# Attention in a two-layer hybrid backbone: score maxima from rounded keys in 64-row tiles, and row sums from eight added tiles

### What does this kernel compute?

```python
def blocked_attention(q, k, v):
    B, T = q.shape[0], q.shape[1]
    nb = T // Q_BLOCK                       # blocks of 128 queries
    qb = q.reshape(B, nb, Q_BLOCK, ATT_KV_HEADS, ATT_GROUP, HEAD_DIM).transpose(1, 0, 2, 3, 4, 5)
    scale = HEAD_DIM ** -0.5

    def one_block(qblk):
        s = jnp.einsum('bqkgd,bskd->bkgqs', qblk, k).astype(jnp.float32) * scale
        p = jax.nn.softmax(s, axis=-1).astype(v.dtype)
        return jnp.einsum('bkgqs,bskd->bqkgd', p, v)
...
```

### What does the change do?

The score matmuls that serve the maxima take the rounded keys alone, 64 rows, without the remainders: even key tiles lie in rows 0 to 63 of `kst`, odd ones in rows 64 to 127, so one head's scores become two matmuls of 512 columns on the two halves of the rows and one of 128 columns. For that ScalarE copies each rounded key tile twice (into `kst2` and into its half of `kst`), in place of one copy of all keys later. GpSimd adds eight tiles of probabilities instead of four, seven additions in a step instead of three. The row sums then need only this sum and the ninth tile, and go with the ninth tile's values in one pass of four 32-column matmuls; `row_sums` goes. This pass stands after key tile 2 instead of 1, ScalarE's copies out after tile 2 instead of 1, and the transposes of the output after tile 4 instead of 3. The row sums are copied and transposed as 64 rows instead of 128. `SCORES_AT` and `PREP` stay.

```diff
-PASSES = 6
-FREED = (1, 1, 2, 2, 6, 6, 6, 5, 5)
+PASSES = 5
+FREED = (1, 1, 2, 2, 3, 3, 4, 4, 5)
+SUMS = NT - 2
...
+        def key_rows(n):
+            return slice(HD, P) if n % 2 and n < NT else slice(0, HD)
...
                     for h in range(HG):
-                        if nk > 1 and h < 3:
+                        if nk > 1:
                             added(h + 1)
                         if nn:
                             diagonal(G, g, h)
+                    for k in range(HG + 1, SUMS + 1) if nk > 1 else ():
+                        added(k)
...
-                    act.drain()
-                    for v in range(HKV):
-                        act.copy(kst2[0:HD, v], kst[0:HD, v])
...
-                    act.copy(kst[0:HD, :, n * P:(n + 1) * P], ps[0:HD, n % 4, 0:2 * P].rearrange("p (a b) -> p a b", b=P)).then_inc(S["k_hi"], 1)
+                    for dst in (kst2[0:HD], kst[key_rows(n)]):
+                        ins = act.copy(dst[:, :, n * P:(n + 1) * P], ps[0:HD, n % 4, 0:2 * P].rearrange("p (a b) -> p a b", b=P))
+                    ins.then_inc(S["k_hi"], 1)
...
-                    if j == 0:
+                    if pk == NT and j < NT - 1:
+                        act.wait_ge(S["sum_done"], START + A - SUMS + max(j, 1))
+                    elif j == 0:
                         act.wait_ge(S["sum_done"], START + A)
...
-                    act.copy(sm_s[:], ps[:, 6, :]).then_inc(S["sm_cp"], n)
+                    act.copy(sm_s[0:HD], ps[0:HD, 6, :]).then_inc(S["sm_cp"], n)
...
-                        if pk > 1 and j == min(1, nk - 1):
+                        if pk > 1 and j == min(2, nk - 1):
                             values_out(G - 1, B)
                             sums_out(G - 1, B)
...
-                    k0, w_ = (0, GRP) if nk == NT else (NT * P, P)
-                    for b in range(3 if nk == NT else 1):
-                        mm = pe.matmul(ps[:, bank + b, 0:w_], q_hi[:, g, h], kst[:, g, k0 + b * w_:k0 + (b + 1) * w_], start=True, stop=True)
-                    mm.then_inc(S["s_ps"], 1)
+                    tiles = kst[:, g, 0:NS * P].rearrange("p (a b c) -> p a b c", b=2, c=P)
+                    for b in range(2):
+                        a = key_rows(b)
+                        pe.matmul(ps[:, bank + b, :], q_hi[a, g, h], tiles[a, :, b], start=True, stop=True)
+                    a = key_rows(NS)
+                    pe.matmul(ps[:, bank + 2, 0:P], q_hi[a, g, h], kst[a, g, NS * P:NT * P], start=True, stop=True).then_inc(S["s_ps"], 1)
...
-                def ninth(G, E, g):
+                def ninth(G, E, A, g):
 
                     pe.wait_ge(S["ex_done"], START + E + NT)
                     pe.wait_ge(S["oy_done"], START + G)
-                    side(0, 32, 5, vst[:, g, 8, 0:32], pr[:, 8], False, True)
-                    side(32, 32, 5, vst[:, g, 8, 32:HD], pr[:, 8], False, True)
-                    side(64, 32, 6, ones[:, 0:32], pr[:, 7], True, False)
-                    side(96, 32, 6, ones[:, 0:32], pr[:, 8], True, False).then_inc(S["pv_done"], 1)
-
-                def row_sums(A, g):
-
-                    pe.wait_ge(S["sum_done"], START + A + 3)
+                    pe.wait_ge(S["sum_done"], START + A + SUMS)
                     side(0, 32, 6, ones[:, 0:32], psm[:, g], True, True)
-                    side(32, 32, 6, ones[:, 0:32], pr[:, 4], True, True)
-                    side(64, 32, 6, ones[:, 0:32], pr[:, 5], False, True)
-                    side(96, 32, 6, ones[:, 0:32], pr[:, 6], False, True).then_inc(S["pv_done"], 1)
+                    side(32, 32, 6, ones[:, 0:32], pr[:, 8], True, True)
+                    side(64, 32, 5, vst[:, g, 8, 0:32], pr[:, 8], False, True)
+                    side(96, 32, 5, vst[:, g, 8, 32:HD], pr[:, 8], False, True).then_inc(S["pv_done"], 1)
...
-                        mm = pe.transpose(ps[:, 6, h * P:(h + 1) * P], sm_s[:, h * P:(h + 1) * P], ident[:])
+                        mm = pe.transpose(ps[:, 6, h * P:h * P + HD], sm_s[0:HD, h * P:(h + 1) * P], ident[0:HD, 0:HD])
...
                             pairs(G - 1, e1, 1 - g, 3)
-                            ninth(G - 1, e1, 1 - g)
-                            row_sums(a1, 1 - g)
-                        if pk > 1 and j == min(3, nk - 1):
+                        if pk > 1 and j == min(2, nk - 1):
+                            ninth(G - 1, e1, a1, 1 - g)
+                        if pk > 1 and j == min(4, nk - 1):
                             if nn:
                                 pe.wait_ge(S["q_lo_done"], START + G + 2)
                             outputs_T(G - 1)
```

More of the change, by code:

```diff
@@ L64 @@
 PREP = ((0, 1), (), (2,), ())
-PASSES = 6
-FREED = (1, 1, 2, 2, 6, 6, 6, 5, 5)
+PASSES = 5
+FREED = (1, 1, 2, 2, 3, 3, 4, 4, 5)
+SUMS = NT - 2
 N_P = 2 * NS * PASSES + 2
-N_A = 2 * NS * 3
+N_A = 2 * NS * SUMS
 START = 8
@@ L454, in counts @@
                 return (NG * L + 2 * NS + g, N_E * L + 2 * NS * NT + g, N_P * L + 2 * NS * PASSES,
-                        N_A * L + 2 * NS * 3)
+                        N_A * L + 2 * NS * SUMS)
             return (NG * L + 2 * t + g, N_E * L + 2 * NT * t + NT * g, N_P * L + 2 * PASSES * t + PASSES * g,
-                    N_A * L + 6 * t + 3 * g)
+                    N_A * L + 2 * SUMS * t + SUMS * g)
         def walk(eng, L, step, between=None):
@@ L998, in values_out @@
                     act.wait_ge(S["ot_ps"], START + G + 1 - n)
-                    act.wait_ge(S["pv_done"], START + B - 1)
+                    act.wait_ge(S["pv_done"], START + B)
                     act.copy(o_s[:], ps[:, 5, :]).then_inc(S["o_cp"], n)
@@ L1503, in keys_lo @@
                     dve.wait_ge(S["k_hi"], 10 * L + n + 1)
-                    dve.tensor_tensor(kst[HD:P, :, c], ps[0:HD, n % 4, 0:2 * P].rearrange("p (a b) -> p a b", b=P),
-                                      kst[0:HD, :, c].bitcast(F32), ALU.subtract).then_inc(S["k_lo"], 1)
+                    low_rows = slice(0, HD) if key_rows(n).start else slice(HD, P)
+                    dve.tensor_tensor(kst[low_rows, :, c], ps[0:HD, n % 4, 0:2 * P].rearrange("p (a b) -> p a b", b=P),
+                                      kst2[0:HD, :, c].bitcast(F32), ALU.subtract).then_inc(S["k_lo"], 1)
                 for n in range(2):
@@ L1534, in maximum @@
                     dve.wait_ge(S["s_ps"], START + HG * G + h + 1)
-                    i_ = ps[:, bank:bank + 3, 0:GRP] if nk == NT else ps[:, 0:1, 0:P]
+                    i_ = ps[:, bank:bank + 3, :].rearrange("p a b -> p (a b)")[:, 0:NT * P].unsqueeze(1) if nk == NT else ps[:, 0:1, 0:P]
                     dve.tensor_reduce(nm[:, g, h:h + 1], i_, AX.XY, ALU.max, negate=True).then_inc(S["mx_done"], 1)
@@ L1549, in outputs @@
                     o3 = zq[:, t, g * 256:g * 256 + 256].rearrange("p (a b) -> p a b", b=HD)
-                    s4 = ps[:, 6, :].rearrange("p (a b c) -> p a b c", b=4, c=32)[:, :, :, 0]
+                    s4 = ps[:, 6, :].rearrange("p (a b c) -> p a b c", b=4, c=32)[:, :, 0:2, 0]
                     dve.tensor_reduce(rinv[:, 0], s4, AX.X, ALU.add)
@@ L2092, in pairs @@
                     pe.wait_ge(S["ex_done"], START + E + 2 * i + 2)
-                    side(0, HD, 5, vst[:, g, 2 * i], pr[:, 2 * i], i == 0, False)
-                    side(HD, HD, 5, vst[:, g, 2 * i + 1], pr[:, 2 * i + 1], i == 0, i == 3).then_inc(S["pv_done"], 1)
-                def ninth(G, E, g):
+                    side(0, HD, 5, vst[:, g, 2 * i], pr[:, 2 * i], i == 0, i == 3)
+                    side(HD, HD, 5, vst[:, g, 2 * i + 1], pr[:, 2 * i + 1], i == 0, False).then_inc(S["pv_done"], 1)
+                def ninth(G, E, A, g):
                     pe.wait_ge(S["ex_done"], START + E + NT)
                     pe.wait_ge(S["oy_done"], START + G)
-                    side(0, 32, 5, vst[:, g, 8, 0:32], pr[:, 8], False, True)
-                    side(32, 32, 5, vst[:, g, 8, 32:HD], pr[:, 8], False, True)
-                    side(64, 32, 6, ones[:, 0:32], pr[:, 7], True, False)
-                    side(96, 32, 6, ones[:, 0:32], pr[:, 8], True, False).then_inc(S["pv_done"], 1)
-                def row_sums(A, g):
-                    pe.wait_ge(S["sum_done"], START + A + 3)
+                    pe.wait_ge(S["sum_done"], START + A + SUMS)
                     side(0, 32, 6, ones[:, 0:32], psm[:, g], True, True)
-                    side(32, 32, 6, ones[:, 0:32], pr[:, 4], True, True)
-                    side(64, 32, 6, ones[:, 0:32], pr[:, 5], False, True)
-                    side(96, 32, 6, ones[:, 0:32], pr[:, 6], False, True).then_inc(S["pv_done"], 1)
+                    side(32, 32, 6, ones[:, 0:32], pr[:, 8], True, True)
+                    side(64, 32, 5, vst[:, g, 8, 0:32], pr[:, 8], False, True)
+                    side(96, 32, 5, vst[:, g, 8, 32:HD], pr[:, 8], False, True).then_inc(S["pv_done"], 1)
                 def values_last(G, E):
@@ L2120, in values_last @@
```

(9 more changed lines are left out.)

### What does the profiler show before the change?

One profiled execution on the slowest core, in us unless ns is written; L12 is line 12 of the kernel. 1 busy time (PEld: TensorE's weight loads), 2 busy tenths in 40 slices (PEclk: granted clock), 3 DMA queues, 4 the chain that ended last, 5 costly groups with the idle time before them and its releaser, 6 DMA issues.

```text
span 3171.0 us, 43665 instructions
## 1 busy us (share of the span) xinstructions
PE 3022.0 (95%) x16241; PEld 2527.9 (80%) x16241; DVE 1921.2 (61%) x3490; ACT 994.5 (31%) x1914; POOL 402.7 (13%) x581
## 2 busy tenths in 40 slices
PE   5999979999899999999979998999989999999998
PEld 4788855568898999988968887555779998899997
DVE  4437677754766777667474577677456444544447
ACT  3212335444412222122353233445262221222212
POOL 1002333321000000000030033434010000000002
PEclk7999989999999999999989999999999999999999
DMA  5431220002222233222121012100211111101112
GB/s 223 157 116 40 72 90 0 0 27 70 80 67 74 87 94 106 67 73 87 54 94 59 31 49 78 44 0 14 84 41 41 53 41 40 54 30 51 44 37 73
DMA packets 93846, 201.46 MB, mean 64 GB/s; under 512 B 12432, under 2 KB 13088, under 8 KB 93024
## 3 DMA queue, kind: packets, MB, share of 16 engines
q1 hardware_dynamic: 78240, 151.76, 14.7%
q0 software_dynamic: 15424, 47.25, 4.4%
HBM read 181.88 MB, written 17.08 MB: 63 GB/s over the span
## 4 chain that ended last, share of the span: by engine, by line
PE 62%; issue 24%; DVE 6%; DMA 2%; ACT 2%; DVEq 1%; POOL 1%; ACTq 1%; POOLq 0%; SPq 0%
PE ps L1866 14%; PE ps L1870 14%; PE ps L1869 14%; PE ps L2086 6%; PE ps L2057 3%; PE ps L2076 2%; PE ps L2077 2%; DVE nm L1536 2%; DMA w_raw<-in_w_slots 1%; PE ps L1984 1%; DVE w_lo L509 1%; DMA modw<-in_w_mod 1%; PE ps L1979 1%; DMA w_raw<-in_m_slots 1%; PE ps L1848 1%
## 5 line engine op out<-in xcount | busy, mean ns | idle before, releaser
L1866 PE MATMUL ps<-hi,w_hi 128*128 128x384 f32 x1584 | 536.2, 339 | 21.2 <-DVEq L447 9.9
L1869 PE MATMUL ps<-lo,w_hi 128*128 128x384 f32 x1584 | 534.1, 337 | 0.0
L1870 PE MATMUL ps<-hi,w_lo 128*128 128x384 f32 x1584 | 534.0, 337 | 0.0
L504 ACT CAST w_hi<-w_raw 128x512 fp32r<-128x512 f32 x368 | 215.0, 619 | 728.1 <-PE ps L1866 680.5
L1866 PE MATMUL ps<-w_hi,hi 128*128 128x512 f32 (+1 forms) x1008 | 388.5, 385 | 4.9 <-ACT stg L832 3.0
L1870 PE MATMUL ps<-w_hi,lo 128*128 128x512 f32 (+1 forms) x1008 | 380.3, 377 | 0.0
L1869 PE MATMUL ps<-w_lo,hi 128*128 128x512 f32 (+1 forms) x1008 | 380.1, 377 | 0.0
L1695 DVE TENSOR_TENSOR ps<-ps,gate 128x512 f32<-128x512 f32 x288 | 201.0, 698 | 240.3 <-PE ps L1870 240.1
L1866 PE MATMUL ps<-w_hi,f_hi 128*128 128x512 f32 x864 | 336.6, 390 | 0.0
L1870 PE MATMUL ps<-w_hi,f_lo 128*128 128x512 f32 x864 | 336.5, 389 | 0.0
L1869 PE MATMUL ps<-w_lo,f_hi 128*128 128x512 f32 x864 | 336.4, 389 | 0.0
(11 more groups left out here) (311 smaller groups left out, 4809.7 us busy)
## 6 DMA issues: line engine op xcount, KB each, us to landing
w_raw<-in_w_slots SPq DMA_DIRECT2D x368, 256.0 KB, 3.2
w_raw<-in_m_slots SPq DMA_DIRECT2D x160, 256.0 KB, 2.9
out<-xr POOLq DMA_DIRECT2D x18, 512.0 KB, 3.2
modw<-in_w_mod SPq DMA_DIRECT2D x4, 2048.0 KB, 15.9
acc<-in_x_in SPq DMA_DIRECT2D x3, 1536.0 KB, 22.4
zq_dram<-stg POOLq DMA_DIRECT2D x18, 256.0 KB, 2.4
xr<-in_x_in POOLq DMA_DIRECT2D x2, 2304.0 KB, 9.3
xr<-out POOLq DMA_DIRECT2D x2, 2304.0 KB, 9.7
```

The source lines that it names most:

```text
L504: act.copy(w_hi[:, j, :], w_raw[:, j % RAW, :]).then_inc(S["w_hi_done"], 1)
L1866: mm = pe.matmul(out, a_hi, b_hi, start=first, stop=False)
L1869: pe.matmul(out, a_hi, b_lo, start=False, stop=False)
L1870: return pe.matmul(out, a_lo, b_hi, start=False, stop=last)
```

### What were the times without the change?

| | |
|---|---|
| median of 3 runs | 3178.14 us (3174.45 to 3179.07) |
| profiled execution | 3172.86 us, span 3171.0 us, mean granted clock 0.974 |
| TensorE matmuls | 3022.0 us busy, 95% of the span |
| VectorE | 1921.2 us, 61% |
| ScalarE | 994.5 us, 31% |
| GpSimd | 402.7 us, 13% |
| stretch of the second layer's attention, 1990 to 2235 us | TensorE 238.80, VectorE 168.05, ScalarE 123.27, GpSimd 91.50 of 245 us |

### What did the forecast say?

A TensorE-VectorE loop through the queries' transposes and both maxima was taken to set the 14.44 us step. +0.3 us a step (+9 us over about 29 full steps) plus 1 us at layer ends gave 3188 us, range 3172 to 3206.

### Did it help?

The edit hardly moved the run time (+0.43%).

The changed kernel takes 3189.27 us (median of 6 runs, 3185.89 to 3191.31) where the kernel before, run beside it, took 3176.04 us (3170.1 to 3179.07). The ratio is 1.0043, 95% interval 1.0031 to 1.0054: slower by 13 us, inside the stated range and on the side that was forecast.

A forecast was written before the change was run, and what follows sets the result against it.

The forecast's parts named there:

- TensorE's savings turn into waiting: Steady attention step, ahead of the third head's scores: TensorE work removed there becomes waiting; at most about 0.1 us is gained.
- the moved output transposes cost 0.6 us a step: Output transposes move from ahead of the third head's scores to after them, entering the loop: +0.6 us a step.
- net +0.3 us a step: Steady step's sum: +0.6 for output transposes, -0.1 ahead of the wait, -0.2 for 64-row tiles; about +9 us over 29 steps.
- the 64-row tiles save 0.1 us for each of two heads: Third and fourth heads' scores, about 0.6 us each, behind the second-maximum wait: 64-row tiles save 0.1 us for each.
- GpSimd has room for four more additions: Each step: four more additions of 1.29 us; all seven take 9.0 of 14.4 us, leaving room for the four diagonals.
- 1 us in all for the ends of both layers and the second key copies: At layer ends row sums wait for the last additions; with the second key copies, 1 us is added.
- The opposite case: Half-height tiles fully side by side, 0.35 us per head, shorter sum transposes 0.3 us: -0.5 us a step, about 3164 us; faster 0.17.

### Why the prediction of a slower kernel held, and where its sum was off

**The main cause.** The change made the kernel 0.43% slower for two reasons of about equal size. In the steady steps it moved TensorE's work from where TensorE waits for a maximum to where it does not: with the ninth tile's pass, ScalarE's copies out and the output's transposes put back to their places the steady step fell from 14.64 to 14.28 us and the kernel from 1.0043 to 1.0020 of the time before. At the end of each layer GpSimd's additional additions held up VectorE: with these cut to 8 columns the last full step fell from 17.68 to 14.26 us and the kernel to 1.0023. With both undone it took 0.9994 (0.9983 to 1.0004), the same as before in sum but not step by step: in the second layer the steady step was 0.23 us shorter than before the change and the last full step 1.1 us, while the first full step was 0.6 us and the two short ones 2.2 us longer.

**That TensorE's savings turn into waiting: right in the main, with the gain too small.** The prediction said that a loop over the queries' transposes, the first and the second maximum sets the step, and that work removed ahead of the third head's scores buys at most 0.1 us. TensorE's busy time in 160 us of steady steps fell from 159.09 to 149.51 us, and the steady step rose from 14.49 to 14.64 us. But from the transposed queries to the third head's scores the time fell by 0.30 us (7.36 to 7.06 us on average). The prediction held the distance of the two maxima fixed at 3.56 us and looked for the gain ahead of the first, in 0.19 us that are VectorE's idle time there; these stayed at 0.19 us. It was the distance that shrank, from 3.57 to 3.32 us on average: the second head's scores had started 2.73 us after the first maximum (2109.77 to 2112.50) and now start 1.41 us after it (2119.03 to 2120.44).

**That the moved output transposes cost 0.6 us a step: too large.** The prediction took the row's duration, 0.6 us for four transposes. These overlap with what follows; the next matmul started 0.35 us after them (2124.89 to 2125.24). With the pass, the copies and the transposes all put back and the late additions cut, the time from the third head's scores to the next transposed queries fell from 7.60 to 7.21 us, so the move cost 0.39 us; the whole step fell by 0.36 us with the places alone put back. Put back by themselves the transposes gave only 0.03 us a step (14.61 us). The copy that feeds them was late, as the ninth tile's pass had been moved too, behind the wait for the first maximum; and the queries' transposes then waited for VectorE, whose copy of the queries took 1.21 us. The prediction's net +0.3 us a step was 0.15 in the trace.

**That the 64-row tiles save 0.1 us for each of two heads: about right in sum, not where it was put.** With the scores 128 rows high again the step was 14.79 us, so the tiles save 0.15 us a step in all, but only 0.07 us of it behind the wait for the second maximum, where the prediction put its 0.2 us. The fourth head's scores took 0.49 us up to the next matmul's start (2126.93 to 2127.42), before 0.61 us (2117.28 to 2117.89); but the score matmul ahead of them took 0.32 us up to their start (2126.61 to 2126.93), before 0.23 us (2117.05 to 2117.28). The page "TensorEngine Tiling (Array Packing)" of the Trainium skill, under Tiling Modes, Key Properties, says that a change of tiling mode drains TensorE. The trace agrees as far as the matmul ahead of the change takes 0.09 us more, though no run here takes the drain apart from other parts of it.

**That GpSimd has room for four more additions: right for the steady step, wrong at the end of the layer.** All seven fit into the period: with four of them cut to 8 columns the steady step was 14.64 us, unchanged. What the prediction left out is what GpSimd does to VectorE. Four subtractions of weight tiles, both inputs in SBUF, took 5.76 us beside the additions, 2.49 us before and 2.50 us with the additions cut. That made the last maxima late, and TensorE waited 2.37 us for the diagonal, the matrix that GpSimd makes of each maximum. The prediction allowed 1 us in all for the ends of both layers and the second key copies; each last full step alone grew by 3.0 us. The page "SBUF — State Buffer" of the Trainium skill, under "Who interferes with whom", states that a VectorE instruction with two SBUF inputs contends with a GpSimd instruction that reads SBUF, and that one with at most one such input, outside the two-port modes, does not. The traces agree: the subtractions were stretched, while the maxima, which read PSUM, took 1.36 us before and after. By that rule the question to put to the trace would have been which two-input VectorE work stands where the new additions go, and whether it is on the chain there. The copy of the queries, which has one input in SBUF, was stretched as well, from 0.33 to 1.22 us; in which mode it ran no run here shows.

**What hit the time.** 3188 us was forecast and 3189.27 measured, but that they agree so closely is luck: the forecast was +10 us on 3178.14 us, and measured were +13 us on 3176.04 us. There was too much in the steady steps (about +9 us, measured 4.1 us in 26 steps and 1.7 us in the two first full ones) and too little at the ends of the layers (+1 us, measured 6.0 us in the last full steps and 2.3 us in the short ones). The opposite case, in which the tiles save 0.7 us and the shorter transposes of the row sums 0.3 us a step, did not come: the tiles saved 0.15 us, and from these transposes to the next matmul it was 0.39 us (2125.88 to 2126.27), before 0.40 us (2116.31 to 2116.71).

**Open.** The two short steps behind each walk took 1.2 us more, and 1.2 to 2.6 us more in the other runs of the changed kernel. TensorE stood idle there for 0.85 us for ScalarE's copy of the output, beside two gaps of 0.72 and 0.78 us that the kernel before had as well, and the granted clock fell to 0.79 where it had stayed at 1.00. The stretch at the lower clock alone lost more than that: from the last matmuls with the values to the next transposes it was 3.59 us (2243.20 to 2246.79) with four matmuls for the row sums, and before 2.01 us (2230.16 to 2232.17) with eight. That the missing row-sum pass opened the new gap, and that this gap lowered the clock, is argued; neither was tried alone.

### What carries over to other kernels?

Before work is taken from the busiest engine, find the wait that closes the loop of a step, and count only what is removed behind it; work that can be moved belongs ahead of it, with all that feeds it moved along. When work goes to GpSimd, look not only at whether GpSimd has room but at which VectorE instructions that work in SBUF, those with two inputs there above all, run beside it in every phase, the last steps of a stage included. Size a moved block of short matmuls by the distance between starts, not by the row's duration.

### What did the runs show of the hardware?

GpSimd's additions more than doubled VectorE's subtractions from SBUF (5.76 us for four in place of 2.50) and made a copy of 256 elements a row 1.22 us long in place of 0.33; GpSimd's own additions grew beside such subtractions, one to 1.71 us from 1.28. The maxima, read from PSUM, stayed at 1.36 us.

At the end of a layer more idle time of TensorE went with a lower clock. The 2.37 us in which TensorE waited for the diagonal cost more than their length. The 4 us behind them (start and end, length, then busy us of TensorE, its weight loads, VectorE, ScalarE and GpSimd, then the granted clock):

```profile
2232.00:2236.00 4.00, 3.75 (x12) 2.67 (x12) 2.68 (x3) 2.37 (x5) 3.71 (x4) 0.61 0.63 181
```

From the diagonal's matmul to the next matmuls with the values the changed kernel took 4.39 us (2232.25 to 2236.64), and the kernel before 3.41 us (2220.04 to 2223.45) at a clock of 1.00. With GpSimd's late additions cut, so without the wait, it was 3.41 us again (2228.01 to 2231.42).

A second such place, with stretches of the kernel before and of the changed one, from the prompt tokens' probabilities to the transposed results:

```profile
2228.00:2234.00 6.00, 4.53 (x30) 2.41 (x30) 1.34 (x4) 3.05 (x6) 0.00 (x0) 1.00 0.00 0
```

```profile
2241.00:2249.00 8.00, 6.21 (x27) 2.42 (x26) 1.45 (x6) 3.19 (x6) 0.00 (x0) 0.79 0.00 0
```

At a granted clock of 1.00 (2.4 GHz) four 64-column matmul passes took 1.08 us in the kernel before; in the changed kernel, part of the time at the lower level of 1.2 GHz, the same four took 1.97 us. TensorE had been idle for 0.85 us ahead of this, and with GpSimd's late additions cut the clock there was 0.79 all the same. In the second layer's first full step the granted clock was 0.98 from 2000 to 2008 us in the kernel before (the step began at 1992.07) and still 0.50 from 2007 to 2011 us in the changed one (it began at 1999.53); that goes with the 0.9 us by which this step is longer. It varied from 14.7 to 16.4 us among the runs with 64-row tiles, and was 15.4 us in both kernels with full-height scores.
